# First projections and first merge gates as three products of rounded parts, with the weights split while the kernel runs

## The chip, the core and the metric

The kernel runs on one core of a Trainium2 chip. TensorE (PE) multiplies; its weight loads are shown as an engine of their own (PEld). VectorE (DVE) and ScalarE (ACT) do elementwise work, SyncE (SP) issues all transfers from HBM here, GpSimd (POOL) is not used. The metric is device time of one execution, in microseconds (us).

## The reference

Two blocks of a network on 256 tokens of width 2048, all in float32. What the change touches lies in the first block and in the modulation of the second:

```python
# first block
hn = rms_norm(h, ln_gain)
z = split_columns(hn @ w_in + b_in)                  # 77 column blocks of 128 without 'merge', 48 of 'merge'
y_a = rglru_branch(z['lru_x'], ...) * silu(z['lru_gate'])       # short convolution, gates, linear recurrence
q, k = rms_norm(split_heads(z[...]), gain)           # norms of queries and keys, per head
y_b = nsa_branch(...)    # 8 heads: compressed, selected and window attention
y_c = fox_branch(...)    # 8 heads: attention with a forget gate
gates = sigmoid(z['merge'])                          # three gates of width 2048
# the three branches are projected, weighted with the gates and summed; then an output projection

# second block: modulation of token rows (c) and of context rows (c_ctx)
mod   = silu(c) @ w_mod + b_mod                      # 6 * 2048: sh1, sc1, g1, sh2, sc2, g2
mod_c = silu(c_ctx) @ w_mod + b_mod                  # of this only shc1 and scc1 are used (there is one layer)
```

The second block goes on with attention, a gated delta rule and a layer of 16384 small experts. The change does not edit those.

## The kernel before

Activations lie with features on the 128 partitions, so `hn` is 16 tiles of 128x256 (feature by token) and one block of 128 output columns is 16 products of a 128x128 weight tile with such a tile, summed in one bank of PSUM. Each float32 product appears in the trace as two MATMUL instructions, so a block is 32 of them.

Each engine has one instruction stream, written out by hand; engines meet only through semaphores. A `Stage` gives each engine a counter of named steps, and `do.wait("act", "root")` waits for such a step of another engine.

**Loads.** Weights stream through `ring`, four slots of 3072 columns, of which a weight block of 1 MB uses the first 2048. SP issues them in a fixed order: 77 blocks of `w_z`, then a "window" of merge-gate blocks (`mg`) mixed with the weights of the recurrence and the compression, then the branch, output and later weights. A block's load waits until PE has used the block four places earlier (`weights_used`). The unused last 1024 columns of the slots, two at a time, hold 1 MB chunks of the modulation weight (`mod_slots`). During the z stage SP alternates: z block k, then modulation chunk k, and chunk k waits until DVE has finished chunk k-2 (`load_mod`, L663 to L665):

```python
if not (isinstance(k, int) and k < 2):
    sp.wait_ge(mod_used, k - 1)
sp.dma_start(mod_slots[u % 2], a["w_mod"][k]...).then_inc(mod_landed[u % 2], 16)
```

SP's stream is in order: while it stands in that wait it issues nothing else.

**z stage** (`n1_pe`, `n1_act`, `n1_dve`). After the first norm PE runs the 77 blocks (L272), ACT moves each from PSUM to `z` with its bias (L653), and DVE works only on the modulation: per chunk two multiply-and-sum operations of 128x2048 (L676), one for the token condition and one for the context, each to one column of `modv`. 77 of the 96 chunks are done here, the other 19 during the second block's projections.

**Merge gates.** The 48 gates are PE work of 16 products each (`gate_units`, L745), spread over the following stages as cover for their chains: gate c+1 behind chunk c of the linear recurrence (`lru_*`), one gate in each of 7 rounds of the key norms (`qk_*`), one in the turning stage (`turn_*`), some in the compression (`cmp_*`), 20 products in each head of the first attention (`nsa_*`), 16 in each head of the second (`fox_*`), and the last 9 alone. ACT takes each finished gate with a tanh (`keep_gate`, L771).

In the recurrence, ACT does two tanh per chunk on PE's products (L840, L841) and two more functions (L843, L844), DVE computes the convolution of the next chunk (L786, L789) and the chunk's factors (L796 to L805). In the key norms ACT takes a square root (L892), DVE a reciprocal of 128x1024 (L912) and four scalings. In the attention heads PE makes scores, DVE and ACT the softmax, PE transposes and multiplies with the values; DVE's last step of a head is `y`. In the second attention DVE also makes two mask rows per head (`r0`, `r1`, L1248) which PE needs for a product `c`; ACT first copies the head's queries and values (L1196, L1199).

Of the kernel before, what the change touches and what calls it, by code (L numbers as in the profile page):

```python
# [14 lines left out]
P = 128  # L15
T = 256
# [53 lines left out]

GATES_FIRST, GATES_TAIL, GATES_QK, GATES_TURN, GATES_CMP, GATES_NSA, GATES_FOX, GATES_REST = 0, 9, 11, 18, 19, 21, 31, 39
# [25 lines left out]
class Steps:  # L97


    def __init__(self, sem, names):  # L100
        self.sem, self.names = sem, names
        assert len(set(names)) == len(names), names

    def at(self, name, it=0):
        return it * len(self.names) + (self.names.index(name) + 1)


class Stage:


    def __init__(self, new_sem, name, rounds, **names):
        self.rounds = rounds
        self.steps = {e: Steps(new_sem(f"{name}_{e}_steps"), n.split()) for e, n in names.items() if n}
# [6 lines left out]
    def finished(self, eng):  # L120

        for s in self.steps.values():
            eng.wait_ge(s.sem, self.rounds * len(s.names))


class Do:
# [14 lines left out]
    def own(self):  # L141

        self.eng.wait_ge(self.mine.sem, self.it * len(self.mine.names) + self.n)
# [43 lines left out]
def build(nc: bass.Bass, a: dict):  # L187
    with ExitStack() as ctx:
# [7 lines left out]
        ring = ctx.enter_context(nc.sbuf_tensor("ring", [P, SLOTS, SLOTW], F32))  # L196
# [5 lines left out]
        x = sb("x", D * T // P)  # L202
# [5 lines left out]
        with nc.sbuf_tensor("area", [P, AREA], F32) as area:  # L208
            pass
        sb("front", FRONT)  # L210
# [52 lines left out]
        gates_kept = new_sem("merge_gates_kept")  # L263

# [14 lines left out]
        def stage(name, rounds, **names):  # L279
            S[name] = Stage(new_sem, name, rounds, **names)  # L280
            return S[name]


        def norm_stage(name, rounds, chunks, extra_act=""):
            return stage(name, rounds, act="squares root", pe="sums", dve="inverse " + " ".join(
                f"scaled{c}" for c in range(chunks)))
# [53 lines left out]
        def softplus_act(do, t1):  # L340
# [4 lines left out]
        HN, ZAT = 0, 4096  # L345
        TMP = ZAT + N_Z * T
# [14 lines left out]
        root = cut(TMP + 4096 + DC * T, T)  # L361
# [15 lines left out]
        st_qk = stage("qk", N_QK // 4, act="root", pe="sums0 sums1", dve="inverse " + " ".join(f"scaled{c}" for c in range(4)))  # L377
# [42 lines left out]
            act="q " + " ".join(f"e{b}{t}" for b, t in BR) + " et0 et1 ctk",  # L420
# [13 lines left out]
        st_fox = stage("fox", BC, act="q v e0 e1 etk", pe="s c turned o",  # L434
# [19 lines left out]
        st_e = norm_stage("norm_e", 1, DC)  # L454
# [25 lines left out]
        st_gain = stage("gain", 1, dve=f"mod0_0 mod0_1 first half_g1 cond_silu mod{N_Z}_0 mod{N_Z}_1 second", act="cond_tanh")  # L480
        st_n2 = [norm_stage(f"norm2_{s}", 1, DC) for s in range(2)]
# [3 lines left out]
        st_cq = norm_stage("norm_cq", 1, 4)  # L485
        st_ckv = norm_stage("norm_ckv", 1, 2)
# [103 lines left out]
        st_np = norm_stage("norm_p", 1, DC)  # L590
# [40 lines left out]
        st_nf = norm_stage("norm_f", 1, DC)  # L631
# [35 lines left out]
        def modulation(dve, first, last, silu, junk):  # L667

            def chunk(k, u, landings):
                dve.wait_ge(mod_landed[u], landings * 16)  # L670
                if not (isinstance(k, int) and k == 0):

                    dve.wait_ge(mod_used, k)
                for c in range(2):
                    half_of = lambda v: v[:, c, :].rearrange("p (b n) -> p b n", b=2)
                    done = nc.vector.scalar_tensor_tensor(out=half_of(junk), in0=mod_slots[u], scalar=1.0, in1=half_of(silu),  # L676
                                                          op0=ALU.mult, op1=ALU.mult, accum_out=modv[:, k, c:c + 1])
# [2480 lines left out]
```

## Time and profile before

| | |
|---|---|
| device time, 3 runs | median 5012.19 us (5006.86 to 12268.06) |
| the profiled execution | 5008.28 us, span 5006.4 us |
| PE busy | 4576.1 us, 91% of the span, 22736 instructions |
| DVE busy | 2506.5 us, 50% |
| ACT busy | 1424.7 us, 28% |
| read from HBM | 729.86 MB, 150 GB/s over the span |

Busy is the time in which an engine had an instruction running. Matmuls overlap in their pipeline, so one matmul record lasts longer than the distance to the next; the distance of starts tells the pace. "Clock" in a stretch is the TensorE clock granted there as a share of full speed, "DMA share" the mean busy share of the core's 16 DMA engines. A row of the timeline merges like instructions that follow each other (x16 is sixteen of them); in brackets stands how long the engine had been idle before and what ended that.

### The profile page before, as it was taken

Reading aid. Unit: us, or ns where it says so; the run is one execution under the profiler, and the core shown is the slowest. Engines: PE = TensorE matmul, PEld = TensorE weight load, DVE = VectorE, ACT = ScalarE, POOL = GpSimd, SP = SyncE. Lnnn points to the kernel's source line nnn. Section 1 sums busy time; section 2 is a strip of 40 time slices with the busy share of each in tenths; the row PEclk is TensorE's granted clock in tenths of the full one; section 3 lists DMA queues with packets and bytes.
Section 4 is the critical chain, followed back from the end, with each engine's and each line's share of the span. In section 5 each row is a group of like instructions: output and inputs, shape, how many; then the busy total and the mean of one; then the engine's idle time right before and its main releaser. Section 6 shows DMA issues by size and latency. Waiting matters only on the chain.

```text
span 5006.4 us, 57535 instructions
## 1 busy us (share of the span) xinstructions
PE 4576.1 (91%) x22736; PEld 3778.7 (75%) x22736; DVE 2506.5 (50%) x4265; ACT 1424.7 (28%) x2544; POOL 0.2 (0%) x4
## 2 busy tenths in 40 slices
PE   6999989999985999998999998909799999999997
PEld 5888877888873458667887887809688888888886
DVE  5666572301013324345776111089566666666665
ACT  1000142200002001234443100117455555555553
POOL 0000000000000000000000000000000000000000
PEclk9999999999997999998999999959899999999999
DMA  7888533245323434120000353302554455554552
GB/s 274 306 305 304 214 130 135 101 135 167 135 101 151 151 116 144 68 87 8 1 1 1 139 164 126 128 7 105 210 199 192 187 212 214 202 200 187 197 214 84
DMA packets 135081, 751.61 MB, mean 150 GB/s; under 512 B 12256, under 2 KB 29792, under 8 KB 66144
## 3 DMA queue, kind: packets, MB, share of 16 engines
q1 hardware_dynamic: 134880, 748.79, 40.6%
q8 instruction: 144, 2.36, 0.2%
q14 instruction: 57, 0.47, 0.0%
HBM read 729.86 MB, written 18.87 MB: 150 GB/s over the span
## 4 chain that ended last, share of the span: by engine, by line
PE 63%; DVE 6%; ACT 2%; issue 1%; DMA 1%; DVEq 0%; SPq 0%; ACTq 0%
PE ps L272 15%; PE ps L2665 14%; PE ps L2641 10%; PE ps L2643 5%; PE ps L759 4%; PE ps L2349 2%; PE ps L2580 1%; PE ps L2179 1%; PE ps L2182 1%; PE ps L2572 1%; PE ps L2170 1%; PE ps L299 1%; PE ps L2228 1%; DVE area L309 1%; PE ps L2227 0%
## 5 line engine op out<-in xcount | busy, mean ns | idle before, releaser
L272 PE MATMUL ps<-area,ring 128*128 128x256 f32 (+1 forms) x5280 | 1283.4, 406 | 50.0 <-ACT area L1413 22.1
L272 PEld LDWEIGHTS ps<-area,ring 128*128 128x128 f32 x5280 | 1006.1, 191 | 327.3 <-issue 201.9
L2641 PE MATMUL ps<-hp_parts,pieces 128*128 128x512 f32 x2048 | 728.7, 400 | 33.3 <-DVE pieces L2737 33.3
L2665 PE MATMUL ps<-pieces,gact_parts 128*128 128x512 f32 x3072 | 706.2, 391 | 5.3 <-issue 2.8
L2665 PEld LDWEIGHTS ps<-pieces,gact_parts 128*128 128x128 f32 x3072 | 576.3, 188 | 127.0 <-DVE pieces L2737 3.7
L676 DVE SCALAR_TENSOR_TENSOR area<-ring,area 128x2048 f32<-128x2048 f32 x192 | 432.4, 2289 | 315.0 <-DMA ring<-w_mod_dram 314.7
L2643 PE MATMUL ps<-hp_parts,pieces 128*128 128x256 f32 x2048 | 576.8, 282 | 0.0
L2737 DVE TENSOR_TENSOR pieces<-ring,pieces 128x512 fp32r<-128x512 f32 x512 | 353.4, 691 | 308.9 <-ACT pieces L2682 308.9
L2641 PEld LDWEIGHTS ps<-hp_parts,pieces 128*128 128x128 f32 x2048 | 386.8, 189 | 129.7 <-issue 25.7
L2682 ACT ACTIVATE pieces<-ring 128x512 fp32r<-128x512 f32 x512 | 323.1, 632 | 400.0 <-PE ps L2643 312.8
L2737 DVE TENSOR_TENSOR pieces<-area,pieces 128x512 fp32r<-128x512 f32 x512 | 352.5, 689 | 162.2 <-ACT pieces L2682 153.5
L2682 ACT ACTIVATE pieces<-area 128x512 fp32r<-128x512 f32 x512 | 322.1, 630 | 312.7 <-PE ps L2665 201.2
L2643 PEld LDWEIGHTS ps<-hp_parts,pieces 128*128 128x128 f32 x2048 | 388.9, 190 | 1.2
L745 PE MATMUL ps<-area,ring 128*128 128x256 f32 x1536 | 341.7, 380 | 0.6 <-ACT area L653 0.6
L745 PEld LDWEIGHTS ps<-area,ring 128*128 128x128 f32 x1536 | 289.6, 190 | 43.0 <-issue 4.3
L759 PE MATMUL ps<-area,ring 128*128 128x256 f32 x1024 | 231.5, 385 | 0.0
L759 PEld LDWEIGHTS ps<-area,ring 128*128 128x128 f32 x1024 | 196.1, 193 | 33.2 <-issue 6.9
L653 ACT ACTIVATE area<-ps,params 128x256 f32 (+1 forms) x77 | 36.5, 474 | 506.5 <-PE ps L272 506.5
L2762 DVE TENSOR_TENSOR area<-area,ps 128x512 f32<-128x512 f32 x256 | 164.5, 684 | 3.9 <-PE ps L2665 3.6
L1289 PE MATMUL ps<-area,ring 128*128 128x256 f32 x768 | 165.9, 379 | 0.0
L1289 PEld LDWEIGHTS ps<-area,ring 128*128 128x128 f32 x768 | 145.9, 190 | 19.8
L299 PE MATMUL ps<-area,consts 128*128 128x256 f32 (+1 forms) x204 | 61.7, 472 | 90.6 <-ACT area L290 90.6
(410 smaller groups left out, 4218.0 us busy)
## 6 DMA issues: line engine op xcount, KB each, us to landing
ring<-u_dram SPq DMA_DIRECT2D x128, 1024.0 KB, 7.0
area<-v_dram SPq DMA_DIRECT2D x128, 1024.0 KB, 8.5
ring<-w_mod_dram SPq DMA_DIRECT2D x96, 1024.0 KB, 7.0
ring<-w_mg_dram SPq DMA_DIRECT2D x80, 1024.0 KB, 4.8
ring<-w_z_dram SPq DMA_DIRECT2D x77, 1024.0 KB, 4.9
ring<-w_branch_dram SPq DMA_DIRECT2D x80, 512.0 KB, 3.5
ring<-w_out_dram SPq DMA_DIRECT2D x32, 1024.0 KB, 4.8
ring<-w_y_dram SPq DMA_DIRECT2D x20, 1024.0 KB, 4.8
```

What stands on the lines that cost most here:

```text
L272: last = nc.tensor.matmul(bank(slot, 0, n) if out is None else out, ring[:, slot, k * P:(k + 1) * P], rhs(k), start=(k == 0), stop=(k == k ...
L299: last = nc.tensor.matmul(sums, ones, squares[:, c, :], start=(c == 0), stop=(c == chunks - 1))
L676: done = nc.vector.scalar_tensor_tensor(out=half_of(junk), in0=mod_slots[u], scalar=1.0, in1=half_of(silu), op0=ALU.mult, op1=ALU.mult, ac ...
L745: last = nc.tensor.matmul(bank(2 + i % 2, 0, T), ring[:, slot, k * P:(k + 1) * P], hn[:, k, :], start=(k == 0), stop=(k == DC - 1))
L759: last = nc.tensor.matmul(bank(6 + i % 2, 0, T), ring[:, slot, k * P:(k + 1) * P], hcat[:, 0, k, :], start=(k == 0), stop=(k == DC - 1))
L1289: last = nc.tensor.matmul(bank(4 + u % 4, 0, T), ring[:, slot, k * P:(k + 1) * P], z[:, y + k, :], start=(k == 0), stop=(k == BC - 1))
L2641: both = nc.tensor.matmul(bank(s).rearrange("p (a t) -> p a t", t=T), piece[:, b, 0, k * P:(k + 1) * P], hp2[:, :, c, :], start=(c == 0), ...
L2643: last = nc.tensor.matmul(bank(s, 0, T), piece[:, b, 1, k * P:(k + 1) * P], hp2[:, 0, c, :], start=False, stop=(c == DC - 1))
L2665: last = nc.tensor.matmul(out, gact[:, k, ga, s, t * P:(t + 1) * P], piece[:, b, va, :], start=(s == 0 and w == 0), stop=(s == GROUP - 1 a ...
L2682: nc.scalar.activation(piece[:, n % NPIECES, 0, :], source, ACT.Copy).then_inc(rounded, 1)
L2737: nc.vector.tensor_tensor(piece[:, b, 1, :], source, piece[:, b, 0, :].bitcast(F32), ALU.subtract).then_inc(remainders, 1)
L2762: last = nc.vector.tensor_tensor(y, y, bank(4 + 2 * (dc % 2) + t), ALU.add)
```

## The change

**z and gates as three products.** A float32 matrix is written as a rounded part (type float32r, made by an ACT copy) and a rest (the difference, made by DVE). Instead of one float32 product, PE makes three products of parts: rounded weight with rounded activation, rounded weight with the rest of the activation, rest of the weight with rounded activation. The product of the two rests is left out. Each is one MATMUL instruction in the trace's terms, so a block is 48 instead of 32 (`three_products`). The activations are split once after the norm (the rounded part lies over `x`, which is loaded a second time ahead of the output projection). The weights are split as they come: ACT rounds a block in two pieces of 128x1024 (`round_z`, `round_gate`), DVE writes the rest over the landed weight (`split_z`, `split_gate`).

**Modulation.** Chunks come in another order (`MOD_ORDER`), and the context product is made only for the 32 chunks that are used (shift and scale of the first norm), not for the other 64. In the z stage chunks 0, 2, ..., 62 have both products. The first product's elementwise result, which is not used, goes to PSUM instead of SBUF, the second's over the chunk itself.

**Key norms.** The reciprocal on DVE and the square root are replaced by logarithm and exponential on ACT.

**Small ones.** The copies of queries and values ahead of the attentions are gone, since PE reads them where they lie; loops of z and of the modulation are written out; several stages share semaphores.

```diff
+        def round_z(act, b):
+            act.wait_ge(landed[b % SLOTS], (b // SLOTS + 1) * 16)
+            if b >= SLOTS:
+                act.wait_ge(weights_used, b - SLOTS + 1)
+            for q in range(2):
+                nc.scalar.activation(z_rounded[(2 * b + q) % 8], raw_piece(b, q), ACT.Copy).then_inc(weights_rounded, 1)
+
+        def split_z(dve, b):
+            for q in range(2):
+                p = 2 * b + q
+                dve.wait_ge(weights_rounded, p + 1)
+                nc.vector.tensor_tensor(rest_piece(b, q), raw_piece(b, q), z_rounded[p % 8].bitcast(F32), ALU.subtract).then_inc(weights_split, 1)
+
+        Z_AHEAD = 3
...
         def n1_act(act):
...
+            for b in range(N_Z):
+                act.wait_ge(weights_used, b + 1)
+                nc.scalar.activation(z[:, b, :], bank(b % SLOTS, 0, T), ACT.Identity, bias=par("b_in", b)).then_inc(evacuated, 1)
+                if b + Z_AHEAD < N_Z:
+                    round_z(act, b + Z_AHEAD)
+
+        def three_products(pe, out, rounded, rest, k, first, last):
+            nc.tensor.matmul(out, rounded, hn_rounded[:, k, :], start=first, stop=False)
+            nc.tensor.matmul(out, rounded, hn_rest[:, k, :], start=False, stop=False)
+            return nc.tensor.matmul(out, rest, hn_rounded[:, k, :], start=False, stop=last)
...
         def n1_dve(dve):
             norm_dve(dve, st_n1, 0, ...)
-            modulation(dve, 0, N_Z, silu1, junk1)
+            split_z(dve, 0)
...
+            for b in range(1, Z_AHEAD):
+                split_z(dve, b)
+            for b in range(N_Z):
+                mod_chunk(dve, b, silu1)
+                if b + Z_AHEAD < N_Z:
+                    split_z(dve, b + Z_AHEAD)
...
+        def round_gate(act, i):
+            at = window_at["mg", i]
+            act.wait_ge(landed[at % SLOTS], (at // SLOTS + 1) * 16)
+            if i < 2:
+                act.wait_ge(mod_used, N_Z)
+            else:
+                act.wait_ge(weights_used, window_at["mg", i - 2] + 1)
+            for q in range(2):
+                nc.scalar.activation(gate_rounded(2 * i + q), raw_piece(at, q), ACT.Copy).then_inc(weights_rounded, 1)
+
+        def split_gate(dve, i):
+            for q in range(2):
+                dve.wait_ge(weights_rounded, GATE_PIECES + 2 * i + q + 1)
...
         def gate_units(pe, first, count):
...
+                if c == 0:
+                    pe.wait_ge(weights_split, GATE_PIECES + 2 * i + q + 1)
+                last = three_products(pe, bank(2 + i % 2, 0, T), gate_rounded(2 * i + q)[:, c * P:(c + 1) * P], ...)
...
         def keep_gate(act, i):
...
+            for j in ROUNDED_AFTER.get(i, (i + 2,)):
+                if j < N_GATES:
+                    round_gate(act, j)
@@ lru_dve @@
             for c in range(BC):
                 if c + 1 < BC:
                     conv(c + 1)
                 chunk(c)
+                split_gate(dve, c + 2)
...
-                do("root", nc.scalar.activation(qk_root[...], ..., ACT.Sqrt, bias=par("eps"), scale=1.0 / P))
+                do("log", nc.scalar.activation(r, ..., ACT.Ln, bias=par("eps"), scale=1.0 / P))
+                do("root", nc.scalar.activation(r, r, ACT.Exp, scale=-0.5))
...
-                do("inverse", nc.vector.reciprocal(r, r))
@@ nsa_dve, end of a head @@
                 do("y", nc.vector.tensor_tensor(y, y, bank(4, 0, T), ALU.mult))
+                for i in range(PER_NSA * h // DC, PER_NSA * (h + 1) // DC):
+                    split_gate(dve, GATES_NSA + i + 2)
...
-                do("q", nc.scalar.activation(fq, z[:, h + Z_FQ, :], ACT.Copy))
-                do("v", nc.scalar.activation(fv, vtf[...], ACT.Copy))
@@ fox_dve, end of a head @@
                 do("y", nc.vector.tensor_tensor(y, y, bank(5, 0, T), ALU.mult))
+                split_gate(dve, GATES_FOX + h + 2)
@@ SP @@
+                if name == "out":
+                    sp.wait_ge(weights_used, window_at["mg", N_GATES - 1] + 1)
+                    sp.dma_start(x[:, :], a["x"]).then_inc(inputs_loaded, 16)
```

**How the streams stand now, at three places.** DVE in the z stage, before: two operations per modulation chunk, and nothing on the z blocks (the rows after the second chunk are a loop of the same).

```order
L309 SCALAR_TENSOR_TENSOR area<-x,params,area 128x256 x15
L676 SCALAR_TENSOR_TENSOR area,mod<-ring,area 128x2048 [waits mod_landed_0]
L676 SCALAR_TENSOR_TENSOR area,mod<-ring,area 128x2048
L676 SCALAR_TENSOR_TENSOR area,mod<-ring,area 128x2048 [waits mod_used,mod_landed_1]
L676 SCALAR_TENSOR_TENSOR area,mod<-ring,area 128x2048
```

The same place now; L760 is `split_z`, L808 the split of the activations, L707 and L710 the two products of a chunk.

```order
L337 SCALAR_TENSOR_TENSOR area<-x,params,area 128x256 x15
L760 TENSOR_TENSOR ring_rounded<-ring,z_rounded 128x1024 [waits weights_rounded] x2
L808 TENSOR_TENSOR hn_rest<-area,x_rounded 128x1024 [waits hn_split_act_steps] x4
L760 TENSOR_TENSOR ring_rounded<-ring,z_rounded 128x1024 [waits weights_rounded] x4
L707 SCALAR_TENSOR_TENSOR ps,mod<-ring,area 128x2048 [waits mod_landed_0]
L710 SCALAR_TENSOR_TENSOR ring,mod<-ring,area 128x2x1024
L760 TENSOR_TENSOR ring_rounded<-ring,z_rounded 128x1024 [waits weights_rounded] x2
L707 SCALAR_TENSOR_TENSOR ps,mod<-ring,area 128x2048 [waits mod_used,mod_landed_1]
L760 TENSOR_TENSOR ring_rounded<-ring,z_rounded 128x1024 [waits weights_rounded] x2
```

Each chunk is now followed by the split of a z block three ahead, which waits for ACT's rounding of that block.

SP at the start of the z stage, in the changed kernel; but for line numbers it reads the same before. L3047 is a z block, L697 a modulation chunk.

```order
L697 DMA ring<-w_mod_dram 128x2x1024
L3047 DMA ring<-w_z_dram 128x2048
L697 DMA ring<-w_mod_dram 128x2x1024 [waits mod_used]
L3047 DMA ring<-w_z_dram 128x2048
L697 DMA ring<-w_mod_dram 128x2x1024 [waits mod_used]
```

The first of these waits belongs to chunk 2, and the z block behind it is block 3. Nothing moved here.

ACT in the linear recurrence, before: the tanh of a gate (L771), then the four steps of a chunk.

```order
L771 ACTIVATE area<-ps,halves 128x256
L840 ACTIVATE area<-ps,halves 128x256
L841 ACTIVATE area<-ps,halves 128x256
L843 ACTIVATE area<-area 128x256
L844 ACTIVATE area<-area 128x256
L771 ACTIVATE area<-ps,halves 128x256
```

And now (L877 the tanh of a gate, L832 `round_gate`, L957 to L961 the chunk):

```order
L832 ACTIVATE ring_rounded<-ring 128x1024 x4
L877 ACTIVATE area<-ps,halves 128x256
L832 ACTIVATE ring_rounded<-ring 128x1024 x2
L957 ACTIVATE area<-ps,halves 128x256
L958 ACTIVATE area<-ps,halves 128x256
L960 ACTIVATE area<-area 128x256
L961 ACTIVATE area<-area 128x256
L877 ACTIVATE area<-ps,halves 128x256
```

The rounding of the gate two ahead now stands between a gate's tanh and the chunk.

## Rows read from the trace of the kernel before

**Rows 1.** Busy time by stretch, z; PE, PEld, DVE, ACT, POOL, clock, DMA share, GB/s
```profile
300.00:560.00 260.00, 260.00 (x1207) 228.87 (x1205) 170.22 (x151) 18.01 (x38) 0.00 (x0) 1.00 0.81 303
```
**Rows 2.** Timeline of z: start, length (us), work, idle before it and its releaser
```profile
301.25 2.29 DVE L676 SCALAR_TENSOR_TENSOR area<-ring,area 128x2048 f32<-128x2048 f32 x1 [2.47 <-DMA ring<-w_mod_dram]
...
308.04 2.29 DVE L676 SCALAR_TENSOR_TENSOR area<-ring,area 128x2048 f32<-128x2048 f32 x1 [2.27 <-DMA ring<-w_mod_dram]
```
**Rows 3.** Timeline, the first chunks of z
```profile
49.14 2.28 DVE L676 SCALAR_TENSOR_TENSOR area<-ring,area 128x2048 f32<-128x2048 f32 x1
...
53.57 0.08 DVE L676 DVE_READ_ACCUMULATOR area<-ring,area 128x1 f32 x1
53.68 0.55 SPq L665 DMA_DIRECT2D ring<-w_mod_dram  x1
...
54.27 0.60 SPq L2917 DMA_DIRECT2D ring<-w_z_dram  x1
```
**Rows 4.** DMA issues from 53 to 56 us: count, KB, us to landing
```profile
ring<-w_mod_dram SPq DMA_DIRECT2D x1, 1024.0 KB, 5.2
ring<-w_z_dram SPq DMA_DIRECT2D x1, 1024.0 KB, 7.1
```
**Rows 5.** Groups by line: busy, mean ns of one, idle before
```profile
L2737 DVE TENSOR_TENSOR pieces<-ring,pieces 128x512 fp32r<-128x512 f32 x512 | 353.4, 691 | 308.9 <-ACT pieces L2682 308.9
...
L880 ACT ACTIVATE area<-area 128x1024 f32<-128x1024 f32 x7 | 7.2, 1047 | 3.7 <-DVE area L1187 3.7
```
**Rows 6.** By tile, hp_parts: count, ns min/median/max, first and last start
```profile
L2643 PEld LDWEIGHTS ps<-hp_parts,pieces x2048: 187/189/333, 3527.9 to 4916.2; 128*128 128x128 f32 x187
...
L2773 DVE TENSOR_TENSOR hp_parts<-area,hp_parts x1: 4425/4425/4425, 3518.3 to 3518.3; 128x4096 fp32r<-128x4096 f32 x1
```
**Rows 7.** Timeline of PE, expert stage
```profile
4008.35 0.40 PE L2641 MATMUL ps<-hp_parts,pieces 128*128 128x512 f32 x1
4008.59 0.28 PE L2643 MATMUL ps<-hp_parts,pieces 128*128 128x256 f32 x1
4008.70 0.40 PE L2641 MATMUL ps<-hp_parts,pieces 128*128 128x512 f32 x1
```
**Rows 8.** Timeline of the linear recurrence
```profile
584.04 7.17 PE L745 MATMUL ps<-area,ring 128*128 128x256 f32 x32 [0.56 <-ACT area L653]
...
591.05 0.59 PE L868 MATMUL ps<-area,ring 128*128 128x256 f32 x2
...
592.11 0.47 ACT L840 ACTIVATE area<-ps,halves 128x256 f32<-128x256 f32 x1 [0.39 <-PE ps L869]
...
596.21 0.42 DVE L805 SCALAR_TENSOR_TENSOR area<-area 128x256 f32<-128x256 f32 x1
...
598.82 0.59 PE L868 MATMUL ps<-area,ring 128*128 128x256 f32 x2
```
**Rows 9.** Timeline of the first attention, one head
```profile
826.54 7.15 PE L745 MATMUL ps<-area,ring 128*128 128x256 f32 x32
826.73 1.02 DVE L1137 SCALAR_TENSOR_TENSOR area<-ps,consts 128x384 f32<-128x384 f32 x2 [1.44 <-PE ps L1105]
...
833.67 0.88 PE L1111 MATMUL ps<-consts,area 128*128 128x128 f32 x6
```
**Rows 10.** Timeline of the second attention, one head
```profile
933.63 0.42 DVE L1270 TENSOR_TENSOR area<-area,ps 128x256 f32<-128x256 f32 x1 [4.45 <-PE ps L1237]
...
933.97 0.48 DVE L1248 TENSOR_SCALAR area<-consts,area 128x128 f32<-128x128 f32 x2
...
934.20 0.89 PE L1221 MATMUL ps<-area 128*128 128x128 f32 x4 [0.60 <-DVE area L1270]
...
944.27 0.89 PE L1221 MATMUL ps<-area 128*128 128x128 f32 x4 [0.60 <-DVE area L1270]
```
**Rows 11.** Timeline of PE before the turning stage
```profile
746.25 5.40 PE L931 MATMUL ps<-consts,area 128*128 128x128 f32 x26 [3.25 <-DVE area L916]
```
**Rows 12.** Busy time by stretch, the turning stage; columns as in rows 1
```profile
746.00:752.00 6.00, 5.64 (x29) 4.62 (x30) 0.10 (x1) 3.64 (x7) 0.00 (x0) 0.72 0.19 75
```

More of the change, by code:

```diff
@@ L1 @@
[L1 removed]
+from contextlib import ExitStack, nullcontext
 import numpy as np
@@ L97, with __init__, total @@
 class Steps:
-    def __init__(self, sem, names):
-        self.sem, self.names = sem, names
+    def __init__(self, sem, names, base=0):
+        self.sem, self.names, self.base = sem, names, base
         assert len(set(names)) == len(names), names
     def at(self, name, it=0):
-        return it * len(self.names) + (self.names.index(name) + 1)
+        return it * len(self.names) + (self.base + self.names.index(name) + 1)
 class Stage:
-    def __init__(self, new_sem, name, rounds, **names):
+    def __init__(self, new_sem, name, rounds, after=None, **names):
         self.rounds = rounds
-        self.steps = {e: Steps(new_sem(f"{name}_{e}_steps"), n.split()) for e, n in names.items() if n}
+        self.steps = {}
+        for e, n in names.items():
+            if n and after is not None:
+                self.steps[e] = Steps(after.steps[e].sem, n.split(), after.total(e))
+            elif n:
+                self.steps[e] = Steps(new_sem(f"{name}_{e}_steps"), n.split())
+    def total(self, e):
+        return self.steps[e].base + self.rounds * len(self.steps[e].names)
     def upto(self, eng, who, name, it):
@@ L120, in finished @@
     def finished(self, eng):
-        for s in self.steps.values():
-            eng.wait_ge(s.sem, self.rounds * len(s.names))
+        for e, s in self.steps.items():
+            eng.wait_ge(s.sem, self.total(e))
 class Do:
@@ L376, in build @@
         qk_squared = new_sem("qk_squared")
-        st_qk = stage("qk", N_QK // 4, act="root", pe="sums0 sums1", dve="inverse " + " ".join(f"scaled{c}" for c in range(4)))
+        st_qk = stage("qk", N_QK // 4, act="log root", pe="sums0 sums1", dve=" ".join(f"scaled{c}" for c in range(4)))
         qk_sq = cut(TMP + 2048, 2, 1024)
@@ L722, in n1_act @@
             norm_act(act, st_n1, 0, xc, sq, root, bank(4, 0, T), T, 1.0 / D)
-            evacuate(act, "z", lambda i: z[:, i, :], lambda i: par("b_in", i))
+            do = Do(act, st_hn, "act")
+            round_z(act, 0)
+            for q in range(4):
+                S["norm_x"].upto(act, "dve", f"scaled{4 * q + 3}", 0)
+                do(f"r{q}", nc.scalar.activation(hn_rounded[:, 4 * q:4 * q + 4, :], hn[:, 4 * q:4 * q + 4, :], ACT.Copy))
+            do.end()
+            for b in range(1, Z_AHEAD):
+                round_z(act, b)
@@ L827, in lru_dve @@
             do.end()
+            for i in range(GATES_QK, GATES_QK + 2):
+                split_gate(dve, i)
         def lru_act(act):
@@ L831, in lru_act @@
             softplus_act(do, lt1)
+            for i in range(2):
+                round_gate(act, i)
             keep_gate(act, 0)
@@ L1298, in merge_dve @@
         def merge_dve(dve):
+            for i in range(GATES_REST + 2, N_GATES):
+                split_gate(dve, i)
             barrier(dve, "fox")
@@ L1462, in n2_dve @@
             do.own()
-            modulation(dve, N_Z, N_MOD, silu2, junk2)
+            for n in range(N_Z, N_MOD):
+                mod_chunk(dve, n, silu2)
+            dve.wait_ge(mod_used, N_MOD)
             mod_biased(do, N_Z, N_MOD)
```

168 lines of the change are left out of this document (103 added, 65 removed).

## The prediction

> **What bounds the kernel now.** I read the busy shares by stretch first, then the timeline of the first projections ("z"), then its first cycle, then the DMA issues. In the z stretch TensorE (PE) never stops: 260.00 of 260 us busy, while the DMA share is 0.81 at 303 GB/s [rows 1]. A full share would be 303 / 0.81 = 374 GB/s, so transfers have little room to come closer together. The period is 6.91 us, PE's 16 products of one block, written as 32 instructions: gate 0, the same work, runs from 584.04 to 591.05 [rows 8]. VectorE (DVE) idles 2.3 to 2.5 us per block, waiting for a modulation weight [rows 2]. So z is paced by PE, the transfers come close, DVE has slack, and PE enters the first gate at 584.04.
>
> **How the queue and DVE stand to each other.** SP issues z block, modulation chunk, z block, modulation chunk, in order; chunk k is issued only after DVE has finished chunk k-2, and z block k+1 stands behind it in the queue. The trace shows it at the start: DVE ends chunk 0 at 53.57 + 0.08 = 53.65, chunk 2 is issued at 53.68, and only then, at 54.27, z block 3 [rows 3]. Today this harms nobody, since DVE takes no part in the z blocks. The change gives DVE the order chunk b, split of block b+3, chunk b+1, and block b+3 is exactly the load that could not be issued before chunk b ended. DVE therefore waits out one whole load in every block, and no look-ahead helps.
>
> **The z stage, step by step.** One cycle, from the end of chunk b to the end of chunk b+1:
> 1. Issue and landing. In the pair just named, with the modulation chunk first, block 3 lands 7.1 us after its issue [rows 4]: 54.27 + 7.1 - 53.65 = 7.72 us after chunk 0.
> 2. ScalarE (ACT) rounds the first half, 128x1024: 1.05 us by a row of that width [rows 5]; the second half runs beside DVE.
> 3. DVE subtracts twice 128x1024. The rows have 691 ns for 512 columns [rows 5] and 4425 for 4096 [rows 6]; the line between them gives 1.22 us each, 2.45 in all.
> 4. Three hand-overs at about 0.05 us: 0.15, an estimate from the 0.03 us between 53.65 and 53.68.
> 5. Chunk b+1: both products take 49.14 to 53.65, 4.51 us [rows 3]; with the second left out 2.30. The first product now writes PSUM, which no row shows; the nearest is that a 256-column operation takes 0.42 us whether it reads SBUF or PSUM [rows 8, 10], so I take the row and allow 0.1 either way, 7 us over z.
>
> Sum 11.37 plus 4.51 or 2.30, so 15.88 or 13.67 us against 6.91 today. Chunks 1 to 74 close such a cycle: 31 of them with both products, 43 with one. 31 x 15.88 + 43 x 13.67 = 1080 us. Ahead of it stand, after 49.14, split 0, four subtractions for the split of the activations, splits 1 and 2 and chunk 0: 2.45 + 4.90 + 4.90 + 4.51, to 65.9. Behind it chunk 76 waits for its own load, 5.2 us [rows 4], and takes 2.3; then come the small softplus steps (an estimate of 4 us for some 15 dependent steps and a table load), and 1.2 us for the first half of gate 0's split. Gate 0 starts at 65.9 + 1080 + 7.5 + 4 + 1.2 = 1159 instead of 584: **575 us later**. The three products themselves are not on this path: with 48 instructions at 0.117 us (below) a block is 5.6 us of PE, less than half the cycle. The saved second chunk products are counted in step 5.
>
> The Trainium skill, "DMA: Bandwidth & Descriptors", section Specifications, gives about 358 GB/s as what HBM yields to one core. By that, two loads of 1 MB last 5.86 us rather than 2.1 MB / 374 = 5.6, and the total would be some 74 x 0.26 = 19 us higher. The trace does not agree [rows 1], so the sum goes by the rows.
>
> **The gates.** In the expert stage a product of rounded parts with 256 columns is followed 0.11 us later by the next one, which has new weights; a pair of 512 and 256 columns takes 0.35 us (4008.35 to 4008.70) [rows 7], a third of that for 256, so I take 0.117. A gate is then 48 x 0.117 = 5.6 us against 6.91: 1.3 us less, at most 61 us over 48 gates, where PE is the bound. But each gate now needs a landed load, two roundings on ACT and two subtractions on DVE, in program order:
> - Linear recurrence, 8 chunks, now 7.77 us apart (591.05 to 598.82) [rows 8]. ACT must round gate c+2 before it may start chunk c, and that load is issued when gate c ends: 0.2 + 5.2 + 2.1 = 7.5 us, where ACT now starts after 1.1. DVE's chunk, done 5.6 us after the gate now (596.63 less 591.05), is done after 12.0; then 1.2 of split and 5.6 of gate: 18.8 per two gates, 9.4 each. +13.
> - First attention, 8 heads. DVE's split (2.45 us) stands between a head's output and the next head's scores, whose chain to the transposes takes 826.73 to 833.67, 6.9 us, now just covered by 7.15 us of gate products [rows 9]. It starts 1.1 us later and its cover shrinks to 5.6; the four units behind it give 0.3 back. +0.8 each, +6; two heads have two splits, +2.
> - Second attention, 8 heads, 10.07 us apart [rows 10]. The dropped copies and the shorter gate give 0.6 + 1.3 back. But after a head's output DVE adds (0.42), splits (its rounding ends 2 us after the output, so to 3.5), and only then makes the mask rows (0.5) that PE needs; PE has 0.9 us of scores meanwhile, so it waits 3.2. +1.3 each, +11.
> - The last 9 gates run alone: 9 x 1.3 = -12.
> - The other 13 gates (tail, key norms, turning, compression): between 13 x 1.3 = 17 gained and four splits ahead of the norms, 10 lost. The norm's reciprocal leaves DVE, but ACT gets a second table switch and the roundings. I take 0.
>
> Together +20, with bounds -60 and +60. The reload of x, one more 2 MB load behind the branch weights, falls into a stretch with 4 blocks loaded ahead: 0. Everything after the merge stays.
>
> **Sum.** 5006.4 + 575 + 20 = 5601 us of span, plus the 1.9 us by which the profiled execution's time exceeds its span: **5603 us**. That execution, 5008.28 us, lies 4 us under the median of the runs shown.
>
> **Rivals.**
> - *The clock falls in the gate stages too.* After 3.25 us without products [rows 11] the granted clock over the next 6 us was 0.72 [rows 12], so part of it ran at 1.2 GHz instead of 2.4: 6 x 0.28 = 1.7 us lost. The waits I find in recurrence and attention are 2.5 to 3.2 us long, 24 of them: +40, 5643. Against it: each is shorter than that one. The Trainium skill, "TensorE: Matmul & The Clock Gate", section on HAM oscillation, says that waits for data between short bursts of products put the clock down each time; the trace agrees at this place. In z it would change no term: a block at 1.2 GHz is 11.3 us, under 13.67.
> - *Rounded products go no faster than a weight load.* The load record lasts 189 ns [rows 6]; if that were the pace, a gate costs 48 x 0.189 = 9.1 us, 48 gates +104 instead of +20: 5687. Against it stands the 0.11 us between products.
> - *Faster: the loads run ahead.* If z block b+3 were on its way before chunk b ends (the wait in front of it does not hold), DVE paces z with 4.51 + 2.45 and 2.30 + 2.45 in turn, 5.86 us on average, and 5.6 at the end: 64 x 5.86 + 13 x 5.6 = 448, gate 0 at 516, 68 earlier; 4960 with my gates, 4880 if PE keeps all 61. It decides from the moment that a load is issued ahead of chunk b's end. Speaks for it: DVE has room. Speaks against it: 53.65, 53.68, 54.27.
> - *Half-way*: the landing in the cycle is much shorter than in the first pair, or the change splits in another order than read: 5150 to 5530.
>
> **Numbers.** Forecast 0.58 (its own range 5550 to 5650), clock 0.20, weight load 0.06, loads ahead 0.08, half-way 0.08. The predicted time is the forecast's, 5603. The range 5530 to 5700 holds the first three, with 0.5 us per cycle of doubt on the landing (37 us) and the gates' bounds. Slower by over 2% (100 us, about what a measurement of this kernel can tell from no change) 0.92; within 2% 0.06 and faster 0.02, from the rival with loads ahead.
>
> **What would show it.** In the changed profile: z ends near 1150; DVE waits about 9 us before every first subtraction, released by ACT, and ACT by the DMA of w_z; every w_z issue follows a chunk's end by 0.6 us; PE is busy about 40% of z, the DMA share is near 0.4. It is wrong if w_z issues come before the chunk ends, if z blocks follow each other in under 10 us, or if gates in the last nine are not near 5.6 us.

## The result, and the profile after

The changed kernel takes 5611.7 us (median of 4 runs, 5608.8 to 5620.4) against 5007.3 us (median of 3), a ratio of 1.121 with a 95% interval of 1.1185 to 1.1229. (A fourth run of the kernel before, 12268 us, stands far outside the others and is left out.) The profiled execution has a span of 5606.9 us. The forecast was 5603 in a range of 5530 to 5700.

The busy shares by stretch come first, as in [rows 1] (columns: stretch, length; PE, PEld, DVE, ACT, POOL busy, clock, DMA share, GB/s). The four stretches are z, the recurrence, the first attention and the last nine gates:

```profile
300.00:560.00 260.00, 140.74 (x847) 137.57 (x846) 99.61 (x87) 42.54 (x54) 0.00 (x0) 0.73 0.39 146
1147.50:1230.00 82.50, 60.74 (x417) 58.65 (x417) 54.95 (x84) 30.57 (x55) 0.00 (x0) 0.83 0.39 136
1386.00:1518.00 132.00, 112.44 (x813) 105.65 (x812) 58.07 (x156) 54.48 (x157) 0.00 (x0) 0.94 0.25 85
1618.00:1669.00 51.00, 51.00 (x436) 51.00 (x435) 19.31 (x17) 19.24 (x25) 0.00 (x0) 1.00 0.47 155
```

z has changed its nature. In the same stretch PE fell from 260 busy us to 141, and the DMA share from 0.81 to 0.39: nothing works at its limit, so something waits in a circle. The timeline of DVE, SP and ACT shows the circle (L707 is the first product of a chunk, L697 the issue of a chunk, L3047 that of a z block, L754 the rounding, L760 the split, L777 ACT's move of a finished block out of PSUM); it answers to [rows 3]:

```profile
401.25 0.14 DVE L707 DVE_READ_ACCUMULATOR ps<-ring,area 128x1 f32 x1
...
401.42 0.55 SPq L697 DMA_DIRECT2D ring<-w_mod_dram  x1
402.17 0.45 SPq L3047 DMA_DIRECT2D ring<-w_z_dram  x1
...
409.29 2.00 ACT L754 ACTIVATE z_rounded<-ring 128x1024 fp32r<-128x1024 f32 x2 [11.25 <-DMA ring<-w_z_dram]
...
410.38 2.36 DVE L760 TENSOR_TENSOR ring_rounded<-ring,z_rounded 128x1024 fp32r<-128x1024 f32 x2 [8.98 <-ACT z_rounded L754]
411.20 0.45 ACT L777 ACTIVATE area<-ps,params 128x256 f32<-128x256 f32 x1
412.66 2.29 DVE L707 SCALAR_TENSOR_TENSOR ps<-ring,area 128x2048 f32<-128x2048 f32 x1
```

The chunk ends at 401.25 + 0.14 = 401.39. Only 0.03 us later SP issues the next modulation chunk that had waited for this, and behind it the z block, at 402.17. ACT starts on that block at 409.29, the split at 410.38, the next chunk at 412.66. The waits of the whole stage, summed (waiter, what it waited for; us in total, times, longest), are the same circle:

```profile
ACT z_rounded L754 <- DMA ring<-w_z_dram: 892.7, 74, 13.5
DVE ring_rounded L760 <- ACT z_rounded L754: 652.0, 73, 9.9
...
SPq L697 <- DVE ps L707: 515.6, 42, 13.3
SPq L697 <- DVE ring L710: 497.4, 32, 55.9
```

ACT waits for the loads, DVE for ACT, SP for DVE: 893, 652 and 962 of 1070 us (of SP's 1013, 51 lie ahead of the stage, in its longest wait). The two loads landed 5.4 and 7.1 us after their issue, close to [rows 4]:

```profile
ring<-w_mod_dram SPq DMA_DIRECT2D x1, 1024.0 KB, 5.4
ring<-w_z_dram SPq DMA_DIRECT2D x1, 1024.0 KB, 7.1
```

From the starts of the gates' first products the program can be cut into stages. All times are us of the two traces; "forecast" is the prediction's term.

| stage | before | after | difference | forecast |
|---|---|---|---|---|
| start to gate 0 (z) | 584.0 | 1147.6 | +563.5 | +575 |
| recurrence, gates 0 to 8 | 62.3 | 82.4 | +20.1 | +13 |
| tail, key norms, turning, compression, gates 8 to 21 | 166.1 | 163.9 | -2.2 | 0 |
| first attention, gates 21 to 31 | 113.1 | 132.2 | +19.1 | +8 |
| second attention, gates 31 to 39 | 78.4 | 92.3 | +13.9 | +11 |
| last nine gates | 62.3 | 51.1 | -11.2 | -12 |
| behind them | 3940.2 | 3937.4 | -2.7 | 0 |

### The profile page after: what moved, and what is told of

Same layout as the page of the kernel before. It is cut to its first block, busy times and chain, and to the rows that moved or that the text cites. A ratio compares the mean times of both kernels' runs of the same rounds, so it can differ in the third digit from the quotient of the medians.

```text
span 5606.9 us, 61388 instructions
## 1 busy us (share of the span) xinstructions
PE 4617.6 (82%) x24736; PEld 3908.5 (70%) x24736; DVE 2612.7 (47%) x4383; ACT 1664.2 (30%) x2781; POOL 0.2 (0%) x4
## 4 chain that ended last, share of the span: by engine, by line
PE 56%; DVE 5%; ACT 2%; issue 1%; DMA 1%; DVEq 0%; SPq 0%; ACTq 0%
PE ps L300 13%; PE ps L2791 12%; PE ps L2767 9%; PE ps L2769 4%; PE ps L865 4%; PE ps L2475 2%; PE ps L2706 1%; PE ps L2305 1%; PE ps L2308 1%; PE ps L2698 1%; PE ps L2296 1%; PE ps L327 1%; PE ps L2354 1%; DVE area L337 0%; PE ps L2353 0%
## 5 line engine op out<-in xcount | busy, mean ns | idle before, releaser
L783 PE MATMUL ps<-x_rounded,z_rounded 128*128 128x256 f32 x1232 | 427.7, 347 | 493.1 <-ACT area L777 477.2
L300 PE MATMUL ps<-area,ring 128*128 128x256 f32 (+1 forms) x2816 | 749.4, 429 | 41.0 <-ACT area L1537 22.1
L300 PEld LDWEIGHTS ps<-area,ring 128*128 128x128 f32 x2816 | 536.6, 191 | 253.7 <-issue 192.5
L783 PEld LDWEIGHTS ps<-x_rounded,z_rounded 128*128 128x128 f32 x1232 | 308.2, 250 | 506.5 <-ACT area L777 490.1
L785 PE MATMUL ps<-x_rounded,ring_rounded 128*128 128x256 f32 x2000 | 636.0, 318 | 0.0
L760 DVE TENSOR_TENSOR ring_rounded<-ring,z_rounded 128x1024 fp32r<-128x1024 f32 x154 | 181.7, 1222 | 661.0 <-ACT z_rounded L754 661.0
L785 PEld LDWEIGHTS ps<-x_rounded,ring_rounded 128*128 128x128 f32 x2000 | 459.9, 230 | 0.0
L754 ACT ACTIVATE z_rounded<-ring 128x1024 fp32r<-128x1024 f32 x154 | 154.1, 1048 | 892.7 <-DMA ring<-w_z_dram 892.7
L784 PE MATMUL ps<-hn_rest,z_rounded 128*128 128x256 f32 x1232 | 414.4, 336 | 0.0
L784 PEld LDWEIGHTS ps<-hn_rest,z_rounded 128*128 128x128 f32 x1232 | 307.9, 250 | 0.0
L707 DVE SCALAR_TENSOR_TENSOR ps<-ring,area 128x2048 f32<-128x2048 f32 x96 | 220.3, 2295 | 185.5 <-DMA ring<-w_mod_dram 185.2
L783 PE MATMUL ps<-x_rounded,ring_rounded 128*128 128x256 f32 x768 | 234.3, 305 | 33.6 <-DVE ring_rounded L838 33.6
```

Source lines behind the costliest of these rows:

```text
L300: last = nc.tensor.matmul(bank(slot, 0, n) if out is None else out, ring[:, slot, k * P:(k + 1) * P], rhs(k), start=(k == 0), stop=(k == k ...
L707: done = nc.vector.scalar_tensor_tensor(out=mod_junk, in0=slot, scalar=1.0, in1=half_of(silu[:, 0, :]), op0=ALU.mult, op1=ALU.mult, accum_ ...
L760: nc.vector.tensor_tensor(rest_piece(b, q), raw_piece(b, q), z_rounded[p % 8].bitcast(F32), ALU.subtract).then_inc(weights_split, 1)
L783: nc.tensor.matmul(out, rounded, hn_rounded[:, k, :], start=first, stop=False)
L784: nc.tensor.matmul(out, rounded, hn_rest[:, k, :], start=False, stop=False)
L785: return nc.tensor.matmul(out, rest, hn_rounded[:, k, :], start=False, stop=last)
```

## Experiments

Eight kernels ran beside the two. Each is the changed kernel with the edit shown.

**The split two ahead instead of three** (`ahead2`).

```diff
-        Z_AHEAD = 3
+        Z_AHEAD = 2
```

> The changed kernel with the split of a z block two ahead instead of three (Z_AHEAD = 2), nothing else. Loop theory: block b+2 was issued after chunk b-1, so the loop of load, rounding, split and chunk now spans two chunks: 15.7 us for two blocks while both products are made (7.85 each), 13.56 for two after that. Gate 0 at about 638 us instead of 1147.6, total about 5102 us. It also shows my sentence that no look-ahead helps to be wrong: a shorter one does. Rival, z is paced by work (rounding, subtractions, or how fast the loads land): nothing changes, 5612.

Measured: 5124.6 us, ratio to the kernel before 1.023 (1.021 to 1.025); gate 0 at 662.5. One number took 485 us off the z stage, though gate 0 came 24 us later than expected. DVE in this run:

```profile
305.10 2.36 DVE L760 TENSOR_TENSOR ring_rounded<-ring,z_rounded 128x1024 fp32r<-128x1024 f32 x2
307.37 2.29 DVE L707 SCALAR_TENSOR_TENSOR ps<-ring,area 128x2048 f32<-128x2048 f32 x1
309.58 0.14 DVE L707 DVE_READ_ACCUMULATOR ps<-ring,area 128x1 f32 x1
314.16 2.36 DVE L760 TENSOR_TENSOR ring_rounded<-ring,z_rounded 128x1024 fp32r<-128x1024 f32 x2 [4.43 <-ACT z_rounded L754]
316.43 2.29 DVE L707 SCALAR_TENSOR_TENSOR ps<-ring,area 128x2048 f32<-128x2048 f32 x1
```

The split at 305.10 starts without a wait; the next, at 314.16, has waited for the load issued after the chunk that ended at 305.18. Two blocks now share one circle, 16.1 us on average (6.78 and 9.36). The expectation had 15.7; the z blocks land later and scatter more, 7.6 us after their issue in the median (6.8 to 9.7) where it was 7.0 (6.5 to 8.0).

**Loads ahead by one or by two places in the queue** (`lag1`, `lag2`).

```diff
+                if name == "z":
+                    for b in range(count + LAG):          # LAG = 1 or 2
+                        if b < count:
+                            ... z block b
+                        if b >= LAG:
+                            load_mod(sp, b - LAG, b - LAG)
+                    continue
```

> The changed kernel with SP issuing z block k+1 ahead of modulation chunk k (one place, where lag2 had two), the split still three ahead. Loop theory: block b+3 waits for chunk b-1, the same distance of two chunks as with the split two ahead, so the same time: gate 0 at about 660 us, total about 5124. If the place of the split on DVE is what matters and not the distance to the issue: 1147 and 5612; if one block of lead is enough to hide a landing: about 505 and 4962.

> The changed kernel with SP issuing z block k+2 ahead of modulation chunk k (every chunk two places later in the queue), DVE's order as it is. Loop theory: block b+3 then waits for chunk b-2 only, the load is landed when DVE wants it, and DVE paces z with 4.50 + 2.36 and 2.29 + 2.36 in turn, 5.8 us a block; gate 0 at about 513 us, total about 4978. Rival one, work paces z: 5612. Rival two, the loads slow each other down when they run three ahead, and a block takes 6.9 us or more: gate 0 at 600, 5065 or more.

Measured: one place 5120.5 us (one run), gate 0 at 658.6: the same as the shorter look-ahead, by another edit. So it is the distance between the split and the chunk that released its load that counts. Two places: 4961.6 us, ratio 0.991 (0.989 to 0.993), gate 0 at 501.6, 82 us earlier than before the change and 11 earlier than expected. Here is z with two places, the stretch first, then DVE:

```profile
100.00:440.00 340.00, 339.14 (x2874) 338.44 (x2873) 330.33 (x294) 140.73 (x178) 0.00 (x0) 1.00 0.95 363
```

```profile
296.22 2.29 DVE L707 SCALAR_TENSOR_TENSOR ps<-ring,area 128x2048 f32<-128x2048 f32 x1
...
298.43 2.28 DVE L710 SCALAR_TENSOR_TENSOR ring<-ring,area 128x2048 f32<-128x2048 f32 x1
...
300.65 2.35 DVE L760 TENSOR_TENSOR ring_rounded<-ring,z_rounded 128x1024 fp32r<-128x1024 f32 x2
302.92 2.29 DVE L707 SCALAR_TENSOR_TENSOR ps<-ring,area 128x2048 f32<-128x2048 f32 x1
...
305.13 2.35 DVE L760 TENSOR_TENSOR ring_rounded<-ring,z_rounded 128x1024 fp32r<-128x1024 f32 x2
307.40 2.29 DVE L707 SCALAR_TENSOR_TENSOR ps<-ring,area 128x2048 f32<-128x2048 f32 x1
```

In these rows DVE has no idle time left: chunk to chunk it takes 6.70 us (296.22 to 302.92) and 4.48 (to 307.40) in turn. Over the stretch DVE is busy 330 of 340 us, PE 339 at full clock, and the DMA share is 0.95, so all three come near their limit together. On average over the first 64 chunks, where the two kinds alternate, a block took 14.6, 8.1 and 5.8 us at a distance of one, two and three chunks; at three the circle no longer decides.

**Only the gates changed** (`gates_only`): z as one float32 product, the splits of its blocks gone.

```diff
-            for b in range(N_Z): ... three_products(pe, bank(b % SLOTS, 0, T), z_rounded[...], rest_piece(b, q)[...], ...)
+            gemm(pe, "z", DC, lambda k: hn[:, k, :])
...
-                mod_chunk(dve, b, silu1)
-                if b + Z_AHEAD < N_Z:
-                    split_z(dve, b + Z_AHEAD)
+                mod_chunk(dve, b, silu1)
+            ... the rests of the activations, after the last block
```

> z as in the kernel before (one float32 product, no splits of its blocks; the unused second modulation products stay out), gates, key norms and all else as in the changed kernel; the rests of the activations are made after z (4.6 us by themselves). If the cost of the gates is independent of z, they lose 39.7 us between gate 0 and the end of the last gate and give 2.7 back behind it, as in the changed kernel's trace: 5006.4 + 4.6 + 39.7 - 2.7, plus 1.9 outside the span: about 5050. Rival: the loss in the gates is a legacy of z (clock, late loads), and the gates by themselves gain up to 1.3 us each: 4950 to 5000.

Measured: 5056.5 us, ratio 1.010 (1.008 to 1.011); z 592.8 us, the recurrence 82.1, the attentions 132.2 and 92.4. These are the numbers of the changed kernel to 0.4 us, and gate 0 to the end of the last gate takes 521.5 us against 521.9 there and 482.2 before: the gates lose their 39 us whatever z does. z was 8.8 us longer than before where 4.6 were expected, and nothing came back behind the gates (3940.9 us). The trace has the other 4 us: DVE makes the rests from 583.43 to 588.06, then the small softplus steps to 591.53 and the first half of gate 0's split, and only then, at 592.81, PE starts gate 0.

**Extra products in the waits** (`fill`, `fill44`, `fill_nsa7`), to hold the clock up where the trace has it at half. In the recurrence (24 and 44 of them) and in the first attention (8):

```diff
                 nc.tensor.matmul(bank(k, T, T), ring[:, slot, P:2 * P], uc[:, k, :], ...).then_inc(weights_used, 1)
+                if c % 2:
+                    for n in range(24):                  # 44 in fill44
+                        nc.tensor.matmul(bank(4 + n % 2, 0, T), hn_rounded[:, 0, 0:P], hn_rounded[:, 1, :], start=True, stop=True)
                 gate_units(pe, (c + 1) * DC, DC)
...
                 gate_units(pe, GATES_NSA * DC + h * PER_NSA, NSA_SPLIT)
+                for n in range(8):                       # fill_nsa7 alone
+                    nc.tensor.matmul(bank(7, 256, P), ident, ident, start=True, stop=True)
                 do.wait("dve", "w21")
```

> The changed kernel with 24 extra products of 256 columns (2.8 us) in the recurrence where PE waits 5.5 us ahead of gates 2, 4, 6 and 8; their result goes to an unused bank. If the lower clock after those waits is a cost of its own: these gates take 6.0 us instead of 7.7, and gate 0 to gate 8 takes 75 us instead of 82.4; total about 5605. If the clock is not on the path (the next load is): 82 us, 5612. If the waits follow the extra products instead of taking them in: 90 us or more.

> As fill, with 44 extra products (5.2 us) ahead of gates 2, 4, 6 and 8, so that of the wait of 5.5 us only some 0.4 us is left; in fill 2.7 us were left and half of the low clock stayed. If the low clock is a cost of its own, the clock stays at 1.00 and gate 0 to gate 8 takes about 75.5 us instead of 82.4. If another wait takes its place: 80 us or more, with the clock at 1.00.

> The changed kernel with 8 extra float32 products of 128 columns (some 1.8 us by the 0.22 us of the scores) in each head of the first attention, ahead of the transposes, where PE waits 2.0 us for DVE; their result goes to unused columns of a bank. If the low clock after this wait is what the heads cost beyond my 0.8 us: the clock stays at 1.00, the four units behind the transposes take 1.4 us instead of 2.7, a head comes out at about 14.8 us instead of 16.0, gate 21 to gate 31 at about 123 us instead of 132.2, total about 5602. If the clock is masked there as in the recurrence: 16.0 and 5611.

Measured (one run each): with 24, 5611.1 us, gates 0 to 8 in 80.8; the clock still fell behind the 2.3 to 2.7 us of idle time left ahead of an even gate, so this run settles nothing. With 44, 5606.1 us; the clock is at 1.00 from 1168 on, the even gates take 5.9 us instead of 7.7, but gates 0 to 8 still take 80.2, where the six runs with the changed kernel's order here took 81.3 to 82.4:

```profile
1168.00:1230.00 62.00, 58.73 (x470) 56.97 (x469) 48.03 (x72) 25.90 (x46) 0.00 (x0) 1.00 0.42 150
```

Much of what the faster gate gave, the odd gate took: at two of three places it now waits 1.45 us for its own split, at the third 0.14. In the recurrence the low clock is worth 1 to 2 of the 20 us. Gate 8, which the table counts to the next stage, has extra products ahead of it too and took 5.7 us instead of 7.6, another 1.9. In the first attention it was otherwise: 5605.3 us, gates 21 to 31 in 124.9 instead of 132.2. The heads that took 16.0 us take 14.5, although PE does more work. The stretch at [1386, 1518], and PE at the head's transposes (L1231 the extra products, L1235 the transposes):

```profile
1386.00:1518.00 132.00, 123.36 (x965) 115.96 (x964) 62.88 (x163) 57.45 (x162) 0.00 (x0) 1.00 0.29 99
```

```profile
1418.66 1.95 PE L1231 MATMUL ps<-consts 128*128 128x128 f32 x16
1420.81 0.87 PE L1235 MATMUL ps<-consts,area 128*128 128x128 f32 x6 [0.20 <-DVE area L1284]
...
1423.16 0.66 PE L1246 MATMUL ps<-area 128*128 128x128 f32 x4
```

In the changed kernel the same place reads:

```profile
1417.67 0.97 PE L1233 MATMUL ps<-consts,area 128*128 128x128 f32 x6 [1.99 <-DVE area L1282]
1418.43 0.63 PE L1235 MATMUL ps<-consts,area 128*15 128x128 f32 x2
...
1421.00 0.41 PE L784 MATMUL ps<-hn_rest,ring_rounded 128*128 128x256 f32 x1
...
1421.43 0.76 PE L1244 MATMUL ps<-area 128*128 128x128 f32 x4
```

From the first transpose to the products with the values it is 2.35 us with the extra products and 3.76 without. So the clock cost 7.3 us of the 19.1.

The clock did not fall behind every such wait, though. In the changed kernel PE waits 1.98 to 2.00 us ahead of the transposes of six heads. Behind four of these waits the clock falls to half for a while (0.58 to 0.62 over the next 4 us); behind two it stays full, and those two heads take 14.5 us with no extra products. The head above and the next one, first the 4 us from the first transpose on, then the wait of the second:

```profile
1417.67:1421.67 4.00, 4.00 (x22) 3.87 (x23) 0.00 (x0) 2.57 (x6) 0.00 (x0) 0.58 0.18 74
1433.70:1437.70 4.00, 4.00 (x31) 3.73 (x32) 0.00 (x0) 2.87 (x6) 0.00 (x0) 1.00 0.01 2
```

```profile
1433.70 0.88 PE L1233 MATMUL ps<-consts,area 128*128 128x128 f32 x6 [1.99 <-DVE area L1282]
```

The length of the wait does not tell the two heads apart; what does is not shown here.

**The steps put into waits, on top of `lag2`** (`best1`).

```diff
             for c in range(BC):                          # lru_act
...
                 do("th", nc.scalar.activation(th[:, k, :], la[:, k, :], ACT.Tanh))
+                round_gate(act, c + 2)
-                keep_gate(act, c + 1)                    # tanh of the gate, then round_gate(c + 3)
+                keep_gate(act, c + 1)                    # tanh alone
...
                 do("guard", ...)                         # nsa_dve
+                for i in later(h - 1):
+                    split_gate(dve, GATES_NSA + i + 2)
                 do.wait("act", "e21")
...
+                if h:                                    # fox_dve
+                    split_gate(dve, GATES_FOX + h + 1)
                 do.wait("pe", "o")
                 do("y", ...)
-                split_gate(dve, GATES_FOX + h + 2)
```

> Queue order of lag2, and in the gate stages the rounding and the split put where ACT and DVE wait anyway: in the recurrence ACT rounds gate c+2 after the four functions of chunk c instead of before them; in the first attention DVE splits after the row maxima of the next head, while ACT makes the exponentials (where the gate is not needed at the next head's start); in the second attention DVE splits while it waits for the head's output. Order theory (what the gates lose comes from the place of these steps): gate 0 to gate 8 about 65 us instead of 82.4, gate 21 to gate 31 110 to 120 instead of 132.2, gate 31 to gate 39 about 68 instead of 92.3; total 4900 to 4915 against 4961.6. Rival, the load of a gate (issued only when the gate two earlier is done) sets the pace in the recurrence, and the wait for the split stays: 82 us there, total about 4930. Rival, the clock stays low after any wait: the stages stay within 5 us of what they are, 4950.

Measured: 4916.7 us, ratio 0.982 (0.980 to 0.983): faster than both kernels, and 2 us above the interval expected. Gates 0 to 8 in 64.5 us, 31 to 39 in 68.7, both within 1 us of what was expected, and 21 to 31 in 123.2, above the 110 to 120: the heads whose split moved take 13.78 us, 0.24 under the 14.02 of the kernel before, but the first head and the two whose gate is needed at once still take 17.3, 14.8 and 16.0. The first was 15.8 in the changed kernel: ahead of its transposes PE waits 3.39 us in both, but here the granted clock is 0.63 over the next 4 us, where it was 1.00. DVE and PE in the recurrence (L838 the split):

```profile
525.60 2.36 DVE L838 TENSOR_TENSOR ring_rounded<-ring,ring_rounded 128x1024 fp32r<-128x1024 f32 x2
...
526.97 0.36 PE L783 MATMUL ps<-x_rounded,ring_rounded 128*128 128x256 f32 x1 [1.45 <-DVE ring_rounded L838]
```

PE's wait for the split is 1.45 us, and about that ahead of the other gates, where it was 5.54 ahead of every second one. Over the 48 gates the program now takes 472.6 us against 482.2 before: of the 61 us that shorter products could give, 10 arrive.

## Why the prediction came out, step by step

**z.** The mechanism and nearly every step hold. Averages over the 73 cycles, forecast in brackets: chunk end to issue of the z block and landing 0.83 + 6.97 = 7.80 (7.72); rounding 1.06 (1.05); the two subtractions 2.36 (2.45); hand-overs about 0 (0.15); a chunk 4.50 or 2.29 (4.51, 2.30). Writing the first product to PSUM cost nothing that shows. The cycles are 15.72 and 13.55 us (15.88, 13.67), which over 31 and 43 of them is the 10 us by which z came out shorter than forecast; the first chunk, at 60.37, was 1 us early. The period of 6.91 us before is right, since the last nine gates came 6.91 us apart, but the row given for it, 584.04 to 591.05, is 7.01 us long.

The granted clock was 0.73 in z, and PE's products were 0.41 us long for part of each block, but PE still waited 6.4 us ahead of the next block, so, as said, it changes no term. PE was busy for 54% of the stretch, not 40%, because I had counted its work at full clock.

```profile
411.75 0.55 PE L783 MATMUL ps<-x_rounded,z_rounded 128*128 128x256 f32 x1 [6.36 <-ACT area L777]
```

The trace puts this wait down to ACT's L777, which had ended a block's evacuation at 411.65. What PE needed was the first half of the split, begun at 410.38; at the 1.2 us of one subtraction it ends at 411.6 as well. Both events come within 0.1 us, and the name in brackets is that of the later one, not of the one that paces.

The second products left out are worth 15.72 - 13.55 = 2.2 us in each of 43 cycles, 93 us of a loss that would else have been larger.

**One sentence was wrong**: "no look-ahead helps". A longer one would not (argued from the queue's order, not run), but a shorter one does, since it puts one more chunk between a load's issue and its split. `ahead2` gained 485 us by that. I had treated the number of blocks ahead as a buffer, where it was the thing that tied the split to the newest load.

**The gates.** The sum was +20, the measured difference +40 up to the last gate. The last nine came at 5.66 us a gate (5.6), so the price of a three-product gate was right, and with it the rival of the weight load fell:

```profile
1655.89 0.28 PE L783 MATMUL ps<-x_rounded,ring_rounded 128*128 128x256 f32 x1
...
1656.24 0.28 PE L783 MATMUL ps<-x_rounded,ring_rounded 128*128 128x256 f32 x1
...
1656.60 0.28 PE L783 MATMUL ps<-x_rounded,ring_rounded 128*128 128x256 f32 x1
```

Where PE has to wait, both the waits and the clock were underestimated:

- *Recurrence*, +20.1 for +13. The order of steps was as read. After gate 4 the load was issued at 1196.72, ACT rounded at 1201.79, the chunk's tanh came only at 1203.70, the split at 1208.24, PE at 1209.61:

```profile
1196.72 0.33 SPq L3039 DMA_DIRECT2D ring<-w_mg_dram  x1
...
1201.79 2.01 ACT L832 ACTIVATE ring_rounded<-ring 128x1024 fp32r<-128x1024 f32 x2 [4.59 <-DMA ring<-w_mg_dram]
...
1203.70 0.46 ACT L957 ACTIVATE area<-ps,halves 128x256 f32<-128x256 f32 x1
...
1208.24 2.36 DVE L838 TENSOR_TENSOR ring_rounded<-ring,ring_rounded 128x1024 fp32r<-128x1024 f32 x2
...
1209.61 0.55 PE L783 MATMUL ps<-x_rounded,ring_rounded 128*128 128x256 f32 x1 [5.54 <-DVE ring_rounded L838]
```

  From the load's issue, when gate 4 ends, to the start of gate 6 it is 12.9 us, forecast 13.2; but that gate then took 7.7 us instead of 5.6. `fill44` says that at full clock only 1 to 2 us of the stage come back, because the next gate then mostly waits for its split. `best1` shows that the place of the rounding was the cause: 17.9 us of the 20.1 are gone with it (16.8 against `lag2`, which has the same queue order).
- *First attention*, +19.1 for +8. The wait was found (1.99 us ahead of the transposes), but not that in some heads the clock then is at half for the transposes and the units behind, 7.3 us by `fill_nsa7`. At full clock a head takes 14.5 us, 0.5 over before, where I had 0.8. With the clock held, 11.8 us are left against my 8: 0.5 in each of five heads, 2.8 in the one behind two splits, 1.7 in the first, and 4.8 at the two ends of the stage. Most of the last is a wait of 3.95 us for mask rows (at 1524.77 in the changed kernel's trace), behind the last head's two splits, for which I had 1 us.
- *Second attention*, +13.9 for +11: PE waits 2.83 us for the mask rows behind the split (1550.04), a little under the forecast's 3.2, and behind every second of these waits the clock falls. Two neighbouring heads, gate to gate (columns as in [rows 1]):

```profile
1539.51:1550.74 11.23, 8.40 (x71) 7.92 (x69) 5.81 (x13) 3.84 (x8) 0.00 (x0) 1.00 0.29 94
1550.74:1563.52 12.78, 9.93 (x71) 9.47 (x69) 5.81 (x13) 3.84 (x8) 0.00 (x0) 0.87 0.26 83
```

  The work is the same, and the head at the lower clock takes 1.55 us more. Three heads are like it, so at least 4.6 of the 13.9 us go with the clock; a head at full clock takes 11.23, 1.16 over before, where I had 1.3. With the split elsewhere the stage takes 68.7 us.
- *The other 13 gates*, -2.2 for 0: the seven key norms gained 6.8 (61.1 us for 68.0), the tail lost 6.3.

So the rival "the clock falls in the gate stages too" came partly true. Against it I had said that the waits are shorter than 3.25 us; the clock fell behind some waits of 2.0 to 2.9 us and not behind others as long. Its price of 40 us was too high: the clock is worth 1 to 2 us in the recurrence, 1.9 in gate 8, 7.3 in the first attention and at least 4.6 in the second, about 15 together. The Trainium skill, "TensorE: Matmul & The Clock Gate", section "HAM oscillation", says that waits for data between short bursts put the clock down; the runs agree only in part, since of six waits of 2.0 us in the first attention four were followed by half clock and two were not.

**How the total came so close.** z was 11.5 us too long, the gates 20 too short, and behind the last gate 2.7 us fewer, about what this part scatters between the runs here (3937.4 to 3940.9): 5603 + 19.7 - 11.5 - 2.7 = 5608.5 for the profiled execution's 5608.8. The hit within 9 us owes something to two errors of opposite sign.

## What to carry to other kernels

When a new step is put behind work on an engine, look up when the data of that step was *issued*, not when it is needed: if the issue waits in an in-order queue for the very instruction in front of the step, each round costs a whole landing, and neither faster products nor free bandwidth show in the time. Such a circle is seen where no engine and no transfer is near its limit and three of them wait for one another; each further round of distance, on either side, shares its length among one more round (14.6, 8.1 and 5.8 us a block here), until an engine is the limit. And a step added for a later product belongs where its engine waits anyway: the same 48 splits cost 39 us at one set of places and left a gain of 10 at another.

## What the runs showed of the hardware that was not expected

- A product of rounded parts took 0.118 us for 256 columns at full clock, also with DMA and DVE near their limit beside it: 5.7 us a block in `lag2`.
- With z's loads ahead, the transfers reached 363 GB/s at a DMA share of 0.95 over 340 us, so 382 at a full share, near the 374 worked out for the kernel before.
- Waits of 1.98 to 2.00 us without products were followed by half clock in four heads of the first attention and by full clock in two. Extra products that nobody reads made that stage 7.3 us shorter.
